# A long-convolution stage with its filter split, filter tiles and transposes moved, and its middle groups written out

### What is the reference?

```python
def implicit_filters(L, w1, b1, freq, w2, b2, w3):
    ...
    filt = (hdn @ f32(w3)).reshape(L, HYENA_ORDER, D_HYENA)
    offset = jnp.abs(pos - L // 2) / (L / 2)
    filt = filt * jnp.exp(-offset[:, None, None] * rates)
    return filt * lax.rsqrt(jnp.sum(filt * filt, axis=0, keepdims=True) + RMS_EPS)

def fft_long_conv(u, h, bias):
    L = u.shape[1]
    n = 2 * L
    uf = jnp.fft.rfft(u, n=n, axis=1)
    hf = jnp.fft.rfft(h, n=n, axis=0)
    y = jnp.fft.irfft(uf * hf[None], n=n, axis=1)[:, L // 2: L // 2 + L]
    return y + u * bias

def hyena_mixer(u_hy, zh, rows, conv_w, conv_b, filt, fbias):
    uv = short_conv(u_hy, conv_w, conv_b, rows).astype(jnp.float32)
    v, x1, x2 = jnp.split(uv, 3, axis=-1)
    fb = fbias.astype(jnp.float32)
    z = x1 * fft_long_conv(v, filt[:, 0], fb[0])
    y = x2 * fft_long_conv(z, filt[:, 1], fb[1])
    return y * jax.nn.silu(zh.astype(jnp.float32))
```

### Which lines change?

Four things. The load and the split of the third weights for group g + 1 move: from the middle of unit 0 of group g to the head of that unit for the split (`high_w3`, `low_w3`), and into group g - 1, behind its spectrum copies, for the load. Ahead of the `x_inner` tiles stands one `f_outer` tile instead of three; the other seven go among the `x_inner` tiles. Four `back_rows` tiles instead of three stand ahead of the first `back` tile, and the last `back_rows` tile stands one place ahead. The loop over groups 1 and 2 becomes Python's, so that both are written out on every engine.

```diff
--- before.py
+++ after.py
@@ -1799,7 +1799,7 @@
 
 
 def early_outer(o):
-    return range(0, 0 if o else 3)
+    return range(0, 0 if o else 1)
 
 
 def inner_and_outer(o):
@@ -1827,7 +1827,7 @@
 def back_tiles(o):
 
     rows, back = [(o, "back_rows", t) for t in range(ROW_TILES)], [(o, "back", t) for t in range(F_TILES)]
-    return rows[0:3] + back[0:1] + rows[3:4] + back[1:2] + rows[4:6] + back[2:4]
+    return rows[0:4] + back[0:1] + rows[4:5] + back[1:2] + rows[5:6] + back[2:4]
 
 
 def back_turn_outer():
@@ -1977,13 +1977,13 @@
         block = ctx.enter_context(nc.Block())
 
         def in_opening(g, tile):
-            return tile[0] == "P" or isinstance(g, int) and g == 0
+            return tile[0] == "P" or g == 0
 
         def place(g, tile):
 
             if in_opening(g, tile):
                 return IN_OPENING[tile]
-            return IN_TAIL[tile] if isinstance(g, int) else IN_GROUP[tile]
+            return IN_TAIL[tile] if g == GROUPS - 1 else IN_GROUP[tile]
 
         def wait_filled(engine, g, tile):
 
@@ -2055,10 +2055,12 @@
                     wait_filled(sp, g, (0, "x_rows", 0))
                     opening.load_x(sp, s, g + 1)
                     wait_count(sp, f_ready, g, 2, 2)
-                    if not (isinstance(g, int) and g == 0):
-                        opening.load_third(sp, d, g + 1)
                     opening.load_bias(sp, d, g + 1)
                 spread_spectrum(g, 0)
+                if g + 2 < GROUPS:
+                    for t in (W_TILES - 2, W_TILES - 1):
+                        wait_taken(sp, g, (0, "in_time", t))
+                    opening.load_third(sp, d, g + 2)
                 if ahead:
                     wait_filled(sp, g, (0, "turn", F_TILES - 1))
                     load_gate(g + 1)
@@ -2074,7 +2076,7 @@
                     load_gates(g + 1)
 
             body(0, True)
-            with sp.Fori(1, GROUPS - 1) as g:
+            for g in range(1, GROUPS - 1):
                 body(g, True)
             body(GROUPS - 1, False)
 
@@ -2097,9 +2099,8 @@
                 add_crossed(g, 1)
 
             body(0)
-            with pool.Fori(1, GROUPS - 1) as g:
+            for g in range(1, GROUPS):
                 body(g)
-            body(GROUPS - 1)
 
         @block.tensor
         def _(pe):
@@ -2164,7 +2165,7 @@
                 if t % 2 == 0:
                     if o:
                         wait_taken(pe, g, (0, "turn", t // 2))
-                    elif isinstance(g, int) and g == 0:
+                    elif g == 0:
                         wait_taken(pe, g, ("P", "turn", t // 2))
                     else:
                         wait_taken(pe, g, (1, "turn", t // 2), 1)
@@ -2235,7 +2236,7 @@
                         for t in range(F_TILES):
                             turn_tile(g, 1, xin, t)
                     signal_rows(g, 1)
-                elif not (isinstance(g, int) and g == 0):
+                elif g:
                     for t in range(S_TILES):
                         outer_signal(g, 0, t)
                     for t in early_outer(0):
@@ -2279,7 +2280,7 @@
                 unit(g, 1, ahead)
 
             body(0, True)
-            with pe.Fori(1, GROUPS - 1) as g:
+            for g in range(1, GROUPS - 1):
                 body(g, True)
             body(GROUPS - 1, False)
 
@@ -2357,14 +2358,14 @@
                     if more:
                         take_turned(g, 1, nat)
                     take_signal_rows(g, 1)
-                elif not (isinstance(g, int) and g == 0):
+                elif g:
+                    if ahead:
+                        high_w3(g, 2)
                     take_outer(g, 0, "x_outer", B, range(0, S_TILES, 2))
                     take_outer(g, 0, "f_outer", Bf, early_outer(0))
                     take_signal_rows(g, 0)
                 if more:
                     take_outer(g, o, "f_outer", Bf, range(len(early_outer(o)), S_TILES))
-                    if ahead and o == 0 and not (isinstance(g, int) and g == 0):
-                        high_w3(g, 2)
                     take_filter_rows(g, o)
                 if ahead:
                     square(g, o, o, in_Bf)
@@ -2390,7 +2391,7 @@
                 unit(g, 1, ahead)
 
             body(0, True)
-            with act.Fori(1, GROUPS - 1) as g:
+            for g in range(1, GROUPS - 1):
                 body(g, True)
             body(GROUPS - 1, False)
 
@@ -2483,15 +2484,15 @@
                     if more:
                         take_turned(g, 1, nat)
                     take_signal_rows(g, 1)
-                elif not (isinstance(g, int) and g == 0):
+                elif g:
+                    if ahead:
+                        low_w3(g, 2)
                     take_outer(g, 0, "x_outer", B)
                     take_signal_rows(g, 0)
                 for t in range(Q_TILES):
                     products(g, o, t)
                 if ahead:
                     if o == 0:
-                        if not (isinstance(g, int) and g == 0):
-                            low_w3(g, 2)
                         weigh(g, 0, 2)
                     sum_squares(g, o + 2, in_Bf)
                 if more:
@@ -2525,7 +2526,7 @@
                 unit(g, 1, ahead)
 
             body(0, True)
-            with dve.Fori(1, GROUPS - 1) as g:
+            for g in range(1, GROUPS - 1):
                 body(g, True)
             body(GROUPS - 1, False)
```

### Where does the old version spend its time?

How to read it: one execution, slowest core, us unless ns; L and a number is a source line. 1 busy time by engine, 2 the same in 40 slices (tenths; PEclk the granted TensorE clock), 3 DMA queues, 4 the chain that set the end, 5 groups by cost and what they waited for, 6 DMA issues and landing times. The chain is left out here.

```text
span 1624.5 us, 23609 instructions
## 1 busy us (share of the span) xinstructions
PE 1556.7 (96%) x8916; PEld 1352.6 (83%) x8916; DVE 691.3 (43%) x1122; ACT 637.6 (39%) x1359; POOL 306.4 (19%) x297
## 2 busy tenths in 40 slices
PE   8799999999999999999999999999999788999997
PEld 3688888888888888888888899999899787888886
DVE  1754420233333333000020477666675567555553
ACT  2885311333222223122112355345454376545551
POOL 1552000000000000000000031211212125665662
PEclk9899999999999999999999999999999999999999
DMA  9232521222212121212122463646445584566651
GB/s 362 91 115 65 192 94 51 79 78 72 78 71 77 71 77 67 83 46 99 51 75 73 165 182 92 198 105 199 107 96 151 178 242 152 178 213 196 210 183 52
DMA packets 127936, 201.69 MB, mean 124 GB/s; under 512 B 12524, under 2 KB 75458, under 8 KB 120935
## 3 DMA queue, kind: packets, MB, share of 16 engines
q1 hardware_dynamic: 127846, 200.49, 39.1%
HBM read 122.42 MB, written 52.86 MB: 108 GB/s over the span
## 5 line engine op out<-in xcount | busy, mean ns | idle before, releaser
L502 PE MATMUL bank<-h_hi,w_hi 128*128 128x512 f32 (+1 forms) x840 | 324.4, 386 | 0.0
L504 PE MATMUL bank<-h_hi,w_lo 128*128 128x512 f32 (+1 forms) x840 | 322.7, 384 | 0.0
L503 PE MATMUL bank<-h_lo,w_hi 128*128 128x512 f32 (+1 forms) x840 | 322.6, 384 | 0.0
L502 PEld LDWEIGHTS bank<-h_hi,w_hi 128*128 128x128 f32 x840 | 158.0, 188 | 31.2 <-issue 0.2
L504 PEld LDWEIGHTS bank<-h_hi,w_lo 128*128 128x128 f32 x840 | 157.8, 188 | 31.2
L503 PEld LDWEIGHTS bank<-h_lo,w_hi 128*128 128x128 f32 x840 | 157.9, 188 | 31.0 <-issue 0.2
L502 PE MATMUL bank<-w_hi,h_hi 128*128 128x512 f32 (+1 forms) x448 | 164.5, 367 | 0.0
L878 DVE SCALAR_TENSOR_TENSOR work<-work,coef 128x504 f32<-128x504 f32 (+1 forms) x84 | 62.3, 742 | 239.8 <-ACT work L658 239.8
L503 PE MATMUL bank<-w_lo,h_hi 128*128 128x512 f32 (+1 forms) x448 | 164.1, 366 | 0.0
L504 PE MATMUL bank<-w_hi,h_lo 128*128 128x512 f32 (+1 forms) x448 | 164.1, 366 | 0.0
L648 ACT ACTIVATE work<-bank 128x512 f32<-128x512 f32 (+1 forms) x72 | 40.6, 565 | 296.5 <-PE bank L504 296.5
(11 more groups left out here) (237 smaller groups left out, 2775.0 us busy)
## 6 DMA issues: line engine op xcount, KB each, us to landing
H<-spectrum SPq DMA_DIRECT2D x192, 128.0 KB, 2.3
stage<-in_w_in SPq DMA_DIRECT2D x18, 1024.0 KB, 5.7
s_hy<-work SPq DMA_DIRECT2D x48, 256.0 KB, 2.2
x<-s_hy SPq DMA_DIRECT2D x8, 1024.0 KB, 4.8
kq<-s_k SPq DMA_DIRECT2D x32, 256.0 KB, 4.7
v<-s_v SPq DMA_DIRECT2D x32, 256.0 KB, 5.0
mb<-s_rows SPq DMA_DIRECT2D x32, 256.0 KB, 5.5
late<-in_x SPq DMA_DIRECT2D x16, 512.0 KB, 4.5
```

The lines of the kernel that those rows point to most:

```text
L502: pe.matmul(out, lhs[0], rhs[0], start=(k == 0), stop=False)
L503: pe.matmul(out, lhs[0], rhs[1], start=False, stop=False)
L504: return pe.matmul(out, lhs[1], rhs[0], start=False, stop=(k == KD - 1))
```

### What were the times without the change?

| | |
|---|---|
| time, median of 3 runs (lowest to highest) | 1628.53 us (1623.78 to 1632.56) |
| profiled execution: own time, span | 1626.3 us, 1624.5 us |
| PE busy | 1556.7 us (96%) |
| DVE busy | 691.3 us (43%) |
| ACT busy | 637.6 us (39%) |
| POOL busy | 306.4 us (19%) |
| Hyena stage in the span | about 911 to 1275 us |

### Faster or slower?

Faster: a run takes 1.1% less time than it did.

The changed kernel took 1611.84 us (median of 4 runs, 1608.15 to 1612.20) against 1628.24 us for the kernel before in the same comparison: ratio 0.9892, 95% interval 0.9877 to 0.9908, so about 17.6 us faster by the ratio, 16.4 us by the medians. The forecast was 9.5 us, and the result lies at the lower end of its range. The profiled execution took 1611.5 us, its span is 1609.7 us, TensorE's mean granted clock 0.991.

A forecast was written before the change was run, and what follows sets the result against it. PE was taken to bound the kernel in the Hyena stage; 4.5 + 1.8 + 3 + 0.5 = about 10 us, less 0.5 us, gave 1628.5 - 9.5 = 1619 us, range 1611 to 1627.

The forecast's parts named there:

- That PE bounds the stage and its stalls are what can be won: Hyena stage: PE bounds the kernel and idles only in short waits; the change aims at three, removing no matmul.
- The transposes, 4.5 us forecast: `back` transposes wait for ACT's copies, some 4.9 us over 8 units; one more tile ahead removes about 4.5 us.
- The filter tiles, 3 us forecast net: Filter transposes wait 3.3 us for DVE's products; two fewer tiles ahead start the chain 1.3 us sooner, net 3 us.
- The split, 1.8 us forecast: `in_time` waits 1.85 us for `w3_lo` in groups 1 and 2; 0.9 us per group won, 1.8 us.
- Writing out, 0.5 us forecast: Loop over groups 1 and 2: PE has no idle time at the loop's turn, so writing out gains 0.5 us.
- the strongest way to the other side: Longer instruction streams stall PE a few us per group, later window load delays spectrum copies: near 1637 us; slower, chance 0.06.
- 0.5 us swallowed by the next stage: Next stage: its DMA waits swallow 0.5 us of the about 10 us gained.

### Why the gain was right in sign and too small by nearly half

**The main cause.** The kernel got 1.1% faster (ratio 0.9892, 0.9877 to 0.9908, about 17.6 us) because TensorE (PE), the bound of this stage, no longer stalls in its inverse transforms and stalls less in front of the next group's filter. The two reorderings carry most of it. The order of the transposes alone made the kernel 7.0 us faster, and undoing it in the changed kernel cost 7.3 us. One filter tile ahead instead of three, alone, made it 6.8 us faster. Writing out the middle groups alone gave 2.9 us (0.7 to 5.0). The split of the weights moved ahead gave 0.94 us in each of two groups in the trace, and nothing that the timed runs resolve. The three single edits together with nothing for the split make 16.7 us. Stretches of the traces compared at full clock, from the start of one unit or group to the next, give about 7.5 us for the transposes, 4.2 for the filter tiles, 1.9 for the split and 0.9 for writing out, 14.5 us; the forecast's sum was 10. The forecast had two faults: it priced a stall of TensorE by its idle time alone, above all in the transposes, and it left the granted clock out.

**That PE bounds the stage and its stalls are what can be won: right, but for the clock.** Matmuls were neither added nor removed. The middle group 1, at full clock in both traces, went from 93.20 to 89.00 us.

**The transposes, 4.5 us forecast, 7.0 to 7.5 us measured: the term that was mis-sized.** The mechanism was right, all waits for ScalarE's copies went. The step that failed took the idle time in the brackets as the whole cost (it reckoned 4.9 us of brackets; the trace of the kernel before lists 15 of them, 4.6 us). With the old order of transposes put back into the changed kernel the brackets summed to 4.2 us, and that kernel took 7.3 us longer; in its trace seven of eight units, all at full clock, are longer by 0.92 to 0.95 us each (time times granted clock gives less, 5.2 to 5.8 us in all). In one unit of the kernel before the same matmuls took 7.89 us with two brackets of 0.37 and 0.32 us, and 6.88 us with the new order. A transpose lasts 0.27 us in the records but the starts in a stream are 0.11 us apart, so each stall costs 0.16 us beyond its bracket; over 16 stalls that is 2.6 us, most of what was missing. The Trainium skill, in "TensorE: Matmul & The Clock Gate", Part 2, "Step-by-step: what each phase is for", says that the drain of one matmul overlaps the filling of the next; the 0.27 and 0.11 us of this trace agree.

**The filter tiles, 3 us forecast net, 6.8 us measured alone.** The chain was told rightly: three vector instructions of 0.69 us per tile set the pace, starting them sooner emptied the wait of the filter's transposes (0.72 to 0.97 us before, 0.19 us at most after), and the outer step is followed by 0.2 to 0.3 us of new waiting, as forecast. At full clock it is worth 4.2 us (1.30, 0.95, 0.95 and 0.99 us in the four groups; time times granted clock gives 4.2 us too), 1.2 us above the forecast; the overlap lost at each stall would explain that, but it was not measured apart here. The rest, about 2.6 us, came with a higher granted clock (mean 0.9898 against 0.9883).

**The clock was left out of the sum, and 2 to 4.5 us came with it.** With three filter tiles ahead, two stalls of up to 0.97 and 1.88 us stand close together in front of the filter's matmuls, and in 8 of 12 such stretches TensorE then ran at 1.2 instead of 2.4 GHz, which cost 1.3 to 1.5 us a time and once 2.7 us; with one tile ahead none of 12 did. The mean granted clock rose from 0.9883 (29 runs) to 0.9910 (4 runs of another comparison), worth 4.5 us of the 17.2 us between the means, if time times clock is taken as the time at full clock. Against the 14.5 us that the traces give at full clock, 2 to 3 us are left. The Trainium skill, in "TensorE: Matmul & The Clock Gate", "A second HAM failure mode: psum-queue depth-cycling", tells of a kernel whose short idle times between groups of matmuls made the clock fall and rise again; these stretches agree. That fewer stalls raised the clock is not shown for the changed kernel: with three tiles restored in it the stalls came back, two stretches of the profiled execution (1615.0 us) were at half clock, yet the mean clock over its four runs was 0.9915, and that kernel was only 1.6 us slower than the changed one, which the runs don't resolve. How much of the clock's part belongs to which edit stays open.

**The split, 1.8 us forecast, 1.9 us in the stage: right in the trace.** It was reckoned that only half of the 1.85 us wait could be won, since the products end just before the split starts; with the split put back the two groups were 0.94 us longer each. In timed runs that kernel was not slower (ratio 0.9893 against 0.9892, intervals of about 0.2% either way).

**Writing out, 0.5 us forecast, 2.9 us measured (0.7 to 5.0), 0.9 us of it at full clock.** The forecast looked for idle time at the loop's turn and found none. The cost was inside the body: the waits for ScalarE's copies in the looped groups were 0.37 and 0.32 us, written out 0.29 and 0.24 us, and each group lost about 0.45 us at full clock. The term was near, and the rest of the 2.9 us is clock or noise. Instruction streams that stall PE, the strongest way to the other side, were not seen: no group of the changed kernel shows such a wait, and PE has no new wait behind the later load of the window.

**0.5 us swallowed by the next stage: not resolved.** PE waits there for loads of `v` as before (4.6 and 0.7 us against 5.1 and 0.4 us), and the stage took 326.0 us against 327.1 us. But over the eight traces the same code took between 322.3 and 328.5 us, so one execution of each says nothing about 0.5 us.

### What carries over to other kernels?

Price a stall of a pipelined engine by the starts of its instructions, with and without the stall, not by the idle time in the bracket: where a matmul lasts 0.27 us and the starts are 0.11 us apart, a 0.3 us wait costs 0.5 us. Where a tile's order is free, put the work that another engine waits for first, and one more independent tile between a copy's source and its reader. When several stalls stand close together on TensorE, look at the granted clock behind them, and allow for it in the range. To price an edit of 1 us in a noisy kernel of 1600 us, compare the same unit from start to start in two traces, where both ran at full clock: here that gave 0.92 to 0.95 us in seven units, where the timed runs gave the sum within a few us.

### What was not expected of the hardware?

- Behind two stalls of together 1.8 to 2.8 us TensorE fell to half clock in 8 of 12 stretches, though PE was busy around them: over 1140 to 1150 us it was busy for 7.41 of 10 us, at a granted clock of 0.83. A single stall of 1.43 us (one filter tile ahead, split in its old place) was followed by none in 4 stretches. A single stall of 3.5 us, at the stage's first `in_time`, was followed by half clock in 7 of 8 traces, of the changed kernel too.
- Runs of one kernel differ with the clock: the kernel before took 1624.07 us at a mean clock of 0.992 and 1631.41 us at 0.987.
- The same waits are about 0.08 us longer in a loop than in written-out code (0.37 against 0.29 us, 0.32 against 0.24 us), and a unit without any other difference took 44.04 against 43.78 us.
